# Scan of a recurrent decoder layer: key and value tiles in the other half of the partitions, their matmuls interleaved with straight ones

### Which function is being tuned?

```python
def wkv7_step(S, inp):
    r, d, k, v, a, b = inp
    sa = jnp.einsum('bhij,bhj->bhi', S, a)
    S = S * d[:, :, None, :] + sa[..., None] * b[:, :, None, :] + v[..., None] * k[:, :, None, :]
    return S, jnp.einsum('bhij,bhj->bhi', S, r)
...
    seq = tuple(t.transpose(1, 0, 2, 3) for t in (rh, dh, kh, vh, -kk, kk * ah))
    S_new, o = lax.scan(wkv7_step, S0.astype(f32), seq)
```

### What was edited?

The tiles `v_tok` and `k_tok`, which `turns` makes from values and keys, now lie with the two heads of a pair exchanged between the partition halves, and so do the masked products `mk`, because their matmuls read one half of the rows and write to the other half of the partitions of another PSUM bank (`cross`). Each such group is issued together with a straight group by `heads_both`: for every pair two straight matmuls, then two crossed ones. This holds for all of `grams` and `turns` of the prompt chunks, and for the three products per chunk of the sequential part that need no state (`value_w`, `value_o`, `value_s`). These three leave `seq_w`: for the even chunk of an iteration two of them go into the last level's `inc_step` and one into the state product of `seq_w`; for the odd chunk they go into the three steps of level m = 4, and the rest of its `seq_w` moves from m = 4 to m = 8. `turns` now waits for both masks of its chunk at once. The tile `b_tok` is copied by VectorE in place of `k_tok`, and ScalarE copies values and keys together. The turns use a broadcast folded identity, and the group accumulates with one start at its first pair. The number of matmuls stays as it was.

```diff
-        self.vb_tok = k.at(f"vb_tok{n}", at + 4 * KB, [P, 2, PAIRS, HD])
-        self.k_tok = k.at(f"k_tok{n}", at + 6 * KB, [P, PAIRS, HD])
+        self.vk_tok = k.at(f"vk_tok{n}", at + 4 * KB, [P, 2, PAIRS, HD])
+        self.b_tok = k.at(f"b_tok{n}", at + 6 * KB, [P, PAIRS, HD])
         self.tt = k.at(f"tt{n}", at + 7 * KB, [P, PAIRS, HD])
-        self.v_tok, self.b_tok = self.vb_tok[:, 0], self.vb_tok[:, 1]
+        self.v_tok, self.k_tok = self.vk_tok[:, 0], self.vk_tok[:, 1]
...
-def heads_turn(pe, out, lhs, ident):
-
+def heads_cross(pe, out, lhs, rhs, stop, done):
+
+    for m in range(PAIRS):
+        for r, other in zip(HALVES, reversed(HALVES)):
+            ins = pe.matmul(out[other, m], lhs[r, m], rhs[r, m], start=(m == 0), stop=stop and m == PAIRS - 1)
+    ins.then_inc(done, 1)
+
+
+def heads_both(pe, straight, cross):
+
+    (out, lhs, rhs, start, stop), (out_x, lhs_x, rhs_x, stop_x, done_x) = straight, cross
     for m in range(PAIRS):
         for r in HALVES:
-            ins = pe.matmul(out[r, m], lhs[r, m], ident[r, r], start=True, stop=True)
+            ins = pe.matmul(out[r, m], lhs[r, m], rhs[r, m], start=start and m == 0, stop=stop and m == PAIRS - 1)
+        for r, other in zip(HALVES, reversed(HALVES)):
+            ins_x = pe.matmul(out_x[other, m], lhs_x[r, m], rhs_x[r, m], start=(m == 0), stop=stop_x and m == PAIRS - 1)
+    if done_x is not None:
+        ins_x.then_inc(done_x, 1)
     return ins
...
         def _(pe):
             ident = k.c("ident")
+            eye = k.c("ident_folded").unsqueeze(1).broadcast_to([P, PAIRS, HD])
 
             def grams(st, c):
                 n = c // 2
                 if n >= 1:
                     pe.wait_ge(st.dve, count(LOCAL_DVE, n - 1, f"inc{LOCAL_LEVELS[-1]}"))
                 b, kk = b_of(c), k_of(c)
-                heads_mm(pe, half(st.bank[0], 0), b, a_of(c))
-                heads_mm(pe, half(st.bank[0], 1), b, r_of(c)).then_inc(st.pe, 1)
-                heads_mm(pe, half(st.bank[1], 0), kk, a_of(c))
-                heads_mm(pe, half(st.bank[1], 1), kk, r_of(c)).then_inc(st.pe, 1)
...
+                    return
+                heads_both(pe, (half(st.bank[0], 0), b, a_of(c), True, True), (half(st.bank[1], 0), kk, a_of(c), True, None))
+                heads_both(pe, (half(st.bank[0], 1), b, r_of(c), True, True), (half(st.bank[1], 1), kk, r_of(c), True, st.pe)).then_inc(st.pe, 1)
 
             def turns(st, c):
...
+                    return
                 pe.wait_ge(st.dve, count(LOCAL_DVE, n, "mask_k"))
-                heads_turn(pe, half(st.bank[1], 0), v_of(c), ident)
-                heads_turn(pe, half(st.bank[1], 1), b_now, ident).then_inc(st.pe, 1)
-
-            def x_step(st, c, m):
+                heads_both(pe, (half(st.bank[0], 0), a_of(c), b_of(c), True, True), (half(st.bank[1], 0), v_of(c), eye, True, None))
+                heads_both(pe, (half(st.bank[0], 1), b_of(c), eye, True, True), (half(st.bank[1], 1), k_of(c), eye, True, st.pe)).then_inc(st.pe, 1)
+
+            def value_w(c):
+                return w_ps, sets[c % 4].mk[:, 0], sets[c % 4].v_tok, False, w_begun
+
+            def value_o(c):
+                return o_ps, sets[c % 4].v_tok, sets[c % 4].mk[:, 1], False, o_begun
+
+            def value_s(c):
+                return s_ps, sets[c % 4].k_tok, sets[c % 4].v_tok, False, s_begun
+
+            def o_free(c):
+
+                if c:
+                    pe.wait_ge(seq_act, count(SEQ_ACT, c - 1, "o"))
+
+            def x_step(st, c, m, cross=None):
                 n = c // 2
                 pe.wait_ge(st.dve, count(LOCAL_DVE, n, "level1" if m == 2 else f"inc{m // 2}"))
-                heads_mm(pe, half(st.bank[0], 0), sets[c % 4].mb[:, 0], st.t[:]).then_inc(st.pe, 1)
-
-            def inc_step(st, c, m):
+                out, lhs, rhs = half(st.bank[0], 0), sets[c % 4].mb[:, 0], st.t[:]
+                if cross is None:
+                    ins = heads_mm(pe, out, lhs, rhs)
+                else:
+                    ins = heads_both(pe, (out, lhs, rhs, True, True), cross)
+                ins.then_inc(st.pe, 1)
+
+            def inc_step(st, c, m, cross=None):
                 n = c // 2
                 pe.wait_ge(st.dve, count(LOCAL_DVE, n, f"x{m}"))
                 if m == 2:
                     pe.wait_ge(st.tok, n + 1)
                 tt = sets[c % 4].tt
-                ins = heads_mm(pe, half(st.bank[1], 0), st.x[:], tt[:])
+                if cross is None:
+                    ins = heads_mm(pe, half(st.bank[1], 0), st.x[:], tt[:])
+                else:
+                    ins = heads_both(pe, (half(st.bank[1], 0), st.x[:], tt[:], True, True), cross)
                 if f"inc{m}" != last_step(c):
                     ins = heads_mm(pe, half(st.bank[1], 1), tt[:], st.x[:])
                 ins.then_inc(st.pe, 1)
 
-            def seq_w(c):
+            def seq_w(c, cross=None):
+
                 cs, st = sets[c % 4], streams[c % 2]
                 if c == 0:
                     pe.wait_ge(state_zero, 2)
                 else:
                     pe.wait_ge(state_done, c)
-                    pe.wait_ge(seq_act, count(SEQ_ACT, c - 1, "o"))
                 pe.wait_ge(st.dve, count(LOCAL_DVE, c // 2, f"inc{LOCAL_LEVELS[-1]}"))
-                heads_mm(pe, w_ps, cs.mk[:, 0], cs.v_tok, True, False)
-                heads_mm(pe, w_ps, a_of(c), state[:], False, True).then_inc(seq_pe, 1)
-                heads_mm(pe, o_ps, cs.v_tok, cs.mk[:, 1], True, False)
+                pe.wait_ge(w_begun, c + 1)
+                if cross is None:
+                    ins = heads_mm(pe, w_ps, a_of(c), state[:], False, True)
+                else:
+                    ins = heads_both(pe, (w_ps, a_of(c), state[:], False, True), cross)
+                ins.then_inc(seq_pe, 1)
+                pe.wait_ge(o_begun, c + 1)
                 heads_mm(pe, o_ps, state[:], r_of(c), False, False)
-                heads_mm(pe, s_ps, cs.k_tok[:], cs.v_tok, True, False)
 
...
             def seq_so(c):
                 cs = sets[c % 4]
                 pe.wait_ge(seq_act, count(SEQ_ACT, c, "u"))
-                heads_mm(pe, s_ps, cs.b_tok, u_new[:], False, True).then_inc(seq_pe, 1)
+                pe.wait_ge(s_begun, c + 1)
+                heads_mm(pe, s_ps, cs.b_tok[:], u_new[:], False, True).then_inc(seq_pe, 1)
                 heads_mm(pe, o_ps, u_new[:], cs.mb[:, 1], False, True).then_inc(seq_pe, 1)
 
                 grams(s0, c0)
                 grams(s1, c1)
                 if i:
-                    seq_w(c0 - 2)
+                    seq_w(c0 - 2, value_s(c0 - 2))
                 turns(s0, c0)
                 if i:
                     seq_u(c0 - 2)
                 turns(s1, c1)
                 for m in LOCAL_LEVELS:
-                    x_step(s0, c0, m)
-                    x_step(s1, c1, m)
+                    before_q = i and m == 4
+                    last = m == LOCAL_LEVELS[-1]
+                    x_step(s0, c0, m, value_w(c1 - 2) if before_q else None)
+                    if before_q:
+                        pe.wait_ge(state_done, c1 - 2)
+                    x_step(s1, c1, m, value_s(c1 - 2) if before_q else None)
                     if i and m == 2:
                         seq_so(c0 - 2)
-                    if i and m == 4:
+                    if before_q:
+                        o_free(c1 - 2)
+                    if i and m == 8:
                         seq_w(c1 - 2)
+                    if i and m == 16:
+                        seq_so(c1 - 2)
+                    inc_step(s0, c0, m, value_o(c1 - 2) if before_q else (value_w(c0) if last else None))
                     if i and m == 8:
                         seq_u(c1 - 2)
-                    if i and m == 16:
-                        seq_so(c1 - 2)
-                    inc_step(s0, c0, m)
-                    inc_step(s1, c1, m)
+                    if last:
+                        o_free(c0)
+                    inc_step(s1, c1, m, value_o(c0) if last else None)
 
             st, c = streams[0], SAMPLE_CHUNK
             grams(st, c)
-            seq_w(NCHUNK - 2)
+            seq_w(NCHUNK - 2, value_s(NCHUNK - 2))
             mean(0)
             mean(1)
             turns(st, c)
             seq_u(NCHUNK - 2)
-            x_step(st, c, 2)
+            x_step(st, c, 2, value_w(NCHUNK - 1))
...
             inc_step(st, c, 2)
+            o_free(NCHUNK - 1)
+            heads_cross(pe, *value_o(NCHUNK - 1))
+            pe.wait_ge(state_done, NCHUNK - 1)
+            heads_cross(pe, *value_s(NCHUNK - 1))
             seq_w(NCHUNK - 1)
...
-                dve.tensor_copy(cs.k_tok[:], half(st.bank[0], 1))
+                dve.tensor_copy(cs.b_tok[:], half(st.bank[0], 1))
...
-                act.copy(sets[c % 4].vb_tok[:], by_kind(st.bank[1])).then_inc(st.tok, 1)
+                act.copy(sets[c % 4].vk_tok[:], by_kind(st.bank[1])).then_inc(st.tok, 1)
```

(26 more changed lines are left out.)

### Where does the old version spend its time?

One profiled execution on the slowest core, in us unless ns is written; L12 is line 12 of the kernel. 1 busy time (PEld: TensorE's weight loads), 2 busy tenths in 40 slices (PEclk: granted clock), 3 DMA queues, 4 the chain that ended last, 5 costly groups with the idle time before them and its releaser, 6 DMA issues. The chain is left out here.

```text
span 2558.9 us, 51909 instructions
## 1 busy us (share of the span) xinstructions
PE 2446.5 (96%) x22194; PEld 2325.6 (91%) x22194; DVE 1125.6 (44%) x2510; ACT 387.9 (15%) x879; POOL 505.1 (20%) x236
## 2 busy tenths in 40 slices
PE   5999999999999899999799999979999999999996
PEld 4999999999999799887499985979999999999995
DVE  4533444433334554343756654137334444433336
ACT  4100000000000314344501123031000000000003
POOL 2311212112111131110500014223112112212200
PEclk8999999999999999999899998989999999999997
DMA  9223221111110231001300002222111011111102
GB/s 325 83 99 99 82 66 50 49 49 48 34 49 17 88 84 55 24 27 57 119 4 4 4 5 67 87 99 83 34 49 40 25 49 49 49 49 49 33 0 78
DMA packets 160617, 151.19 MB, mean 59 GB/s; under 512 B 21472, under 2 KB 141969, under 8 KB 160072
## 3 DMA queue, kind: packets, MB, share of 16 engines
q1 hardware_dynamic: 159944, 146.75, 18.3%
q10 hardware_dynamic: 144, 2.23, 0.2%
q0 software_dynamic: 384, 0.07, 0.0%
HBM read 137.98 MB, written 11.34 MB: 58 GB/s over the span
## 5 line engine op out<-in xcount | busy, mean ns | idle before, releaser
L475 PE MATMUL bank<-hh,f_up_hi 128*128 128x364 f32 (+1 forms) x2112 | 696.5, 330 | 9.4 <-ACT hh L415 9.4
L476 PE MATMUL bank<-hl,f_up_hi 128*128 128x364 f32 (+1 forms) x2112 | 694.4, 329 | 0.0
L477 PE MATMUL bank<-hh,f_up_lo 128*128 128x364 f32 (+1 forms) x2112 | 694.4, 329 | 0.0
L928 DVE TENSOR_TENSOR f_prod<-f_silu,bank 128x364 f32<-128x364 f32 x132 | 70.2, 532 | 778.5 <-PE bank L477 778.5
L475 PEld LDWEIGHTS bank<-hh,f_up_hi 128*128 128x128 f32 x2112 | 397.5, 188 | 15.6 <-issue 14.8
L490 DVE SCALAR_TENSOR_TENSOR x<-bank,mods,x 128x364 f32<-128x364 f32 (+2 forms) x552 | 310.2, 571 | 200.5 <-PE bank L477 185.3
L476 PEld LDWEIGHTS bank<-hl,f_up_hi 128*128 128x128 f32 x2112 | 397.7, 188 | 0.0
L477 PEld LDWEIGHTS bank<-hh,f_up_lo 128*128 128x128 f32 x2112 | 397.5, 188 | 0.0
L762 POOL TENSOR_TENSOR f_up_lo<-f_up_raw,f_up_hi 128x2048 fp32r<-128x2048 f32 x44 | 203.0, 4614 | 818.3 <-DVE f_up_hi L915 818.3
L475 PE MATMUL bank<-f_a_hi,f_dn_hi 128*128 128x364 f32 (+1 forms) x1056 | 347.4, 329 | 0.0
L477 PE MATMUL bank<-f_a_hi,f_dn_lo 128*128 128x364 f32 (+1 forms) x1056 | 346.9, 329 | 0.0
(11 more groups left out here) (354 smaller groups left out, 2792.4 us busy)
## 6 DMA issues: line engine op xcount, KB each, us to landing
f_up_raw<-in_ffn_w_gu SPq DMA_DIRECT2D x88, 512.0 KB, 5.0
f_dn_raw<-in_ffn_w_down SPq DMA_DIRECT2D x22, 1024.0 KB, 7.7
ada<-in_w_ada SPq DMA_DIRECT2D x12, 1024.0 KB, 16.0
late<-in_w_ada SPq DMA_DIRECT2D x12, 1024.0 KB, 5.0
w_in_raw<-in_w_in SPq DMA_DIRECT2D x16, 512.0 KB
gates<-in_w_ada SPq DMA_DIRECT2D x8, 1024.0 KB, 7.2
x_in<-in_x_prompt SPq DMA_DIRECT2D x8, 512.0 KB, 8.9
gate<-in_w_ada SPq DMA_DIRECT2D x4, 1024.0 KB, 11.0
```

The costliest lines, as they stand in the source:

```text
L475: pe.matmul(out, wh, rh, start=(n == 0), stop=False)
L476: pe.matmul(out, wh, rl, start=False, stop=False)
L477: ins = pe.matmul(out, wl, rh, start=False, stop=(n == last))
L928: dve.tensor_tensor(prod[u % 2][:, 0:n], silu[u % 2][:, 0:n], k.psum[2 * (u % 2) + 1][:, 0:n], ALU.mult).then_inc(up_free, 1)
```

### How long did it take before?

| what | value |
|---|---|
| median of 3 runs | 2559.45 us (2559.12 to 2560.1) |
| the profiled execution's own time | 2560.75 us |
| its span | 2558.9 us |
| TensorE matmul busy | 2446.5 us, 96% |
| VectorE busy | 1125.6 us, 44% |
| ScalarE busy | 387.9 us, 15% |
| GpSimd busy | 505.1 us, 20% |
| from 1355 to 1386 us, one stretch of the scan: TensorE, VectorE busy | 29.20 us, 18.35 us of 31 |
| granted TensorE clock in that stretch | 1.00 |

### What was expected?

TensorE was taken to set the scan's pace, VectorE close behind and limiting grams and turns after the change; 4 to 4.8 us over seven iterations, 1.5 in the first, about 1 in the tail: 30 to 36 us, so 2527 us (2517 to 2548).

### Did it help?

New time over old: 0.9957, so close to no change.

The changed kernel takes 2549.93 us (median of 5 runs, 2546.23 to 2550.49) against 2559.45 us before (also 5 runs, 2559.12 to 2560.1); the ratio is 0.9957, with a 95% interval of 0.9943 to 0.9972. The span of the profiled execution falls from 2558.9 to 2548.4 us. (That execution of the changed kernel took 2550.15 us, near the top of its five.)

The account below looks back on a forecast made before the run.

Parts of the forecast that it names:

- A straight and a crossed group overlap: Paired groups in the scan: a double group of 16 matmuls takes an estimated 0.5 to 0.65 us instead of 0.93.
- slower double groups: Scan iterations: an allowance of 0.3 to 0.8 us, since issue may not keep up with the paired matmuls.
- The rival, no overlap and 2565 us: Straight and crossed groups share output columns, a pair takes 0.93 us, first mask 0.5 to 0.9 us later; chance of slower 0.07.
- VectorE becomes the limit: Grams and turns: with 8 pairings VectorE's about 8.5 us replaces TensorE's about 11.6 us, saving 3 us.
- Level m = 4, saving 2.3 us: Level m = 4 of an iteration: 5.73 us falls to about 3.4 without its five inserted groups.
- 0.9 us given back at m = 8: Level m = 8 of an iteration: the state products moved there cost 0.9 us back.
- First iteration and tail: Ends of the scan: 1.5 us saved in the first iteration and about 1 us in the tail.
- The sum itself: Whole scan: 4 to 4.8 us per iteration over seven iterations, plus first iteration and tail, 30 to 36 us saved.

### Why was the prediction wrong: the instructions ran dry where the array overlapped?

**The main cause.** The forecast was 2527 us (2517 to 2548), a gain of 32 us; the measured time is 2549.93 us, a gain of 9.5 us. Interleaved matmuls use TensorE's instructions at twice the rate. These arrive in blocks of 16 KB, 256 records each, never closer than 3.33 us in this scan, and a block lasts 1.9 us at the double pace. So TensorE stopped 16 times in 200 us of the scan for 16.1 us in total, with no engine and no data awaited. All 16 stops lie a whole number of 256 records apart, give or take one, and end 2.2 to 2.8 us after a block's transfer began. The kernel before, and the changed kernel with all its crossed groups made straight, have no such stop there. With the same gram products (the first matmuls of an iteration) issued as matmuls of 128 columns, which halves their instructions, the stops fell to 7.0 us and the kernel took 2530.14 us.

One iteration, cut at the same steps in three traces (us; each entry is a difference of two starts in the timelines; a mask is VectorE's product that follows the grams, m counts the levels of the triangular inverse, "wide grams" is the kernel with 128 columns):

| stretch | before | changed | changed, wide grams | forecast saving |
|---|---|---|---|---|
| first mask to second step of m = 2 | 10.55 | 9.12 | 8.08 | 3 |
| to first step of m = 4 | 3.40 | 4.95 | 3.40 | 0 |
| level m = 4 | 5.73 | 3.48 | 3.65 | 2.3 |
| m = 8 to the next first mask | 12.01 | 13.02 | 12.96 | -0.9 |
| whole iteration | 31.69 | 30.57 | 28.09 | 4 to 4.8 |

- **A straight and a crossed group overlap: right, and better than estimated.** The estimate was 0.5 to 0.65 us for the double group; it is 0.47 us, the time of one single group. This agrees with the Trainium skill, page "TensorEngine Tiling (Array Packing)", section "64×64 Mode (4 tiles)", which lists all four pairings of row and column halves as tiles of their own. The 0.3 to 0.8 us set aside for slower double groups was not needed.
- **The rival, no overlap and 2565 us: refuted** by the same starts. With all groups straight in the new places the kernel took 2556.74 us, so the overlap is what brings the gain and the new places bring only 0.1%.
- **"VectorE becomes the limit" in grams and turns, saving 3 us: the step that failed.** It took the pace of the array, with an allowance for issue in each double group, but not for a supply that gives out after some of them. Two stops of 1.3 us fell into this stretch, VectorE waited 1.68 and 0.71 us for TensorE behind them, and the stretch saved 1.4 us. With half the instructions in grams it saved 2.5 us. Two readings behind the 3 us are slightly off: from the first group of grams to the end of the wait it is 11.75 us, not 11.6, and the parts of VectorE's "about 8.5 us" add up to 8.3.
- **Not in the forecast at all: the clock.** The granted clock was at 1.2 GHz for 3.4 us in five of seven iterations (between 1294 and 1506 us), and single groups took 0.86 us instead of 0.47. It cost 1.55 us in the iteration shown, as much as the stops kept back in its first stretch (3 us forecast, 1.4 us saved). With wide grams the clock was 1.00 from 1290 to 1490 us in the traced execution, and the stretch was back at 3.40 us. Each fall came at the end of a run of idle pieces in grams and turns. That the idle time is its cause isn't shown: no run held the stops and removed the fall alone, and one iteration of the changed kernel (from 1324 us) had two stops of 1.3 and 1.5 us and kept the higher clock.
- **Level m = 4, saving 2.3 us, and 0.9 us given back at m = 8: right**, 2.25 and 1.0 us measured.
- **First iteration and tail:** 1.5 and 1 us were forecast; the first iteration went from 24.3 to 24.0 us, and what follows the last set of masks got 2.1 us shorter. The first mask of the scan came 1.5 us later than before (1270.16 against 1268.70 us), which the forecast didn't have.
- **The sum itself:** 3 and 2.3 us saved, 0.9 us given back and 0.3 to 0.8 us for slower double groups make 3.6 to 4.1 us an iteration, not the 4 to 4.8 us that went into the forecast, and about 2528 to 2532 us in all. This slip is small beside the 23 us by which the forecast was off.

Where fewer instructions were asked of the supply, the time came near the forecast: with wide grams the kernel took 2530.14 us against 2527 forecast, and in the trace of its fastest execution (2524.68 us) seven iterations took 27.5 us each, 4.2 us less than before. Some of its stops were left, and 0.2 us of an iteration is the wide matmuls' own gain on the array, so this is not the changed kernel without stops.

The Trainium skill, page "Runtime: NRT & Kernel Launch", section "Instruction fetch mechanics", says that each engine's instructions are refilled in 16 KiB blocks of 256 instructions, and that crossing a block's end is mostly hidden. The trace agrees with the size (packets of 16 KB, 256 records from stop to stop) and, for straight code, with the rest; at the double pace it is not hidden, and the measured stops, up to 1.6 us long, decide.

### What carries over to other kernels?

Before small matmuls are overlapped in the quarters of the array, count the instructions of the stretch as well as its array time: here one block of 256 records per 3.2 to 3.3 us was the most that arrived (3.7 us where TensorE stopped twice in a row), and code that fits four 64x64 matmuls into the time of two needs more in bursts. Pair the overlap with fewer, wider instructions (one stationary operand, 128 moving columns). The sign of it in a trace: idle times that the profile gives to "issue", each ending 2.2 to 2.8 us after a packet of the instruction queue has started, a multiple of 256 records apart.

### What did the runs show of the hardware that was not expected?

- Overlap reaches over whole groups: eight straight matmuls followed by eight crossed ones took about 0.6 us, without any interleaving in the program, against 0.93 us for sixteen straight ones (starts every 0.47 us).
- The stops look alike: both in the iteration shown ended 2.5 to 2.6 us after a block's transfer began, although its packet took only about 1.2 us.
- Idle pieces of 1.3, 1.3 and 1.9 us, one behind the other in grams and turns, were followed by 3.4 us at the lower clock; with pieces of 0.6, 1.0 and 1.9 us, in the kernel with wide grams, the clock stayed at its higher level. But pieces of 1.3, 1.5, 0.9 and 1.5 us, between 1324.7 and 1334.3 us of the changed kernel, were not followed by a fall, so the length of the pieces alone doesn't tell.
